# Activation rows of the feed-forward stages at 1024- or 1152-byte steps, at a fixed distance from the weights

### What does this kernel compute?

```python
def swiglu(u, w_gate, w_up, w_down):                 # block 1, both layers, hidden width 2816, 256 tokens
    return (jax.nn.silu(u @ w_gate) * (u @ w_up)) @ w_down

def sq_relu_mlp(x, w1, w2):                          # block 2, both layers, hidden width 4096, 272 tokens
    h = jax.nn.relu(x @ w1)
    return (h * h) @ w2

h = h + swiglu(rms_norm(h, g_ffn[layer]), ...)       # stages gu0/dn0, gu1/dn1 of the kernel
h = h + sq_relu_mlp(rms_norm_2(h, mlp_norm[i]), ...) # stages up2/dn2, up3/dn3 (up3/dn3 on the 256 real tokens)
```

### What was edited?

Rows that the four feed-forward stages read get their own layouts: a base, an offset inside the row, a step from row to row, and the distance from the high to the low part, all in elements of 4 bytes. The step is 256 elements (1024 bytes) for 256 tokens and 288 (1152 bytes) for 272; `uhi_ulo` grows from 4352 to 4736 elements, `ahi_alo` from 17408 to 18560. Other stages keep their rows of 272 in the same two buffers. What is written, read and multiplied stays the same.

```diff
+U_ROWS = {1: (16, 0, 256, 2176), 3: (80, 0, 256, 2176), 5: (16, 0, 288, 2368), 7: (48, 0, 256, 2176)}
+A_ROWS = {'gu0': (48, 0, 256, 8704), 'gu1': (16, 0, 256, 8704), 'up2': (16, 0, 288, 9280), 'up3': (16, 0, 256, 8704)}
...
-        both_u = sb("uhi_ulo", 2 * DC * T, F32R)[:, :].rearrange("p (h c t) -> p h c t", h=2, t=T)
-        uhi, ulo = both_u[:, 0, :, :], both_u[:, 1, :, :]
-        both_t = sb("ahi_alo", 2 * FC2 * T, F32R)
+        u_t = sb("uhi_ulo", 4736, F32R)
+        uhi, ulo = (u_t[:, i * DC * T:(i + 1) * DC * T].rearrange("p (c t) -> p c t", t=T) for i in range(2))
+        both_t = sb("ahi_alo", 18560, F32R)
...
+        def rows_of(t, layout, chunks, n):
+            base, inner, step, lo = layout
+            two = t[:, 0:2 * lo].rearrange("p (h x) -> p h x", h=2)[:, :, base:base + chunks * step]
+            return two.rearrange("p h (c t) -> p h c t", t=step)[:, :, :, inner:inner + n]
+        def u_rows(k):
+            return rows_of(u_t, U_ROWS[k], DC, T if k == 5 else SEQ)
+        def u_part(k, part, m, cols):
+            if k in U_ROWS:
+                return u_rows(k)[:, part, m, :]
+            return (uhi, ulo)[part][:, m, cols]
+        def a_rows(name):
+            return rows_of(both_t, A_ROWS[name], FC2 if name[:2] == "up" else FC1, T if name == "up2" else SEQ)
-        def hidden_at(t, at, cols):
-            w = cols.stop - cols.start
+        def hidden_at(name, part, at, cols):
+            base, inner, step, lo = A_ROWS[name] if name in A_ROWS else (0, cols.start, T, FC2 * T)
+            w, first = cols.stop - cols.start, part * lo + base + inner + at.c * step
...
-                pe.matmul(dst, hi, both[:, :, c0 + i, FIRST], start=first and i == 0, stop=end, skip_group_check=True)
-                mm = pe.matmul(dst[:, 0:SEQ], lo, both[:, 0, c0 + i, FIRST], start=False, stop=end, skip_group_check=True)
+                pe.matmul(dst, hi, both[:, :, c0 + i, :], start=first and i == 0, stop=end, skip_group_check=True)
+                mm = pe.matmul(dst[:, 0:SEQ], lo, both[:, 0, c0 + i, :], start=False, stop=end, skip_group_check=True)
...
-            act.activation(uhi[:, m, cols], h[:, m, cols], ACT.Copy, scale=u_gain(k, name, m)).then_inc(u_hi, 1)
+            act.activation(u_part(k, 0, m, cols), h[:, m, cols], ACT.Copy, scale=u_gain(k, name, m)).then_inc(u_hi, 1)
...
-                            wide_mm(pe, n0 + (j * per + u), bank[(b0 + j).mod(4)][:, :], both, u * DC, min(DC, kc - u * DC), u == 0, u == per - 1,
+                            wide_mm(pe, n0 + (j * per + u), bank[(b0 + j).mod(4)][:, :], a_rows(HIDDEN[name]), u * DC, min(DC, kc - u * DC), u == 0, u == per - 1,
...
-                        wide_mm(pe, n0 + j, bank[(b0 + j).mod(4)][:, :], both_u, 0, DC, True, True, x)
+                        wide_mm(pe, n0 + j, bank[(b0 + j).mod(4)][:, :], u_rows(norm), 0, DC, True, True, x)
```

More of the change, by code:

```diff
@@ L181, in program @@
         wlo = sb("wlo", RING * UNIT, F32R)[:, :].rearrange("p (s n) -> p s n", s=RING)
-        both_u = sb("uhi_ulo", 2 * DC * T, F32R)[:, :].rearrange("p (h c t) -> p h c t", h=2, t=T)
-        uhi, ulo = both_u[:, 0, :, :], both_u[:, 1, :, :]
-        both_t = sb("ahi_alo", 2 * FC2 * T, F32R)
+        u_t = sb("uhi_ulo", 4736, F32R)
+        uhi, ulo = (u_t[:, i * DC * T:(i + 1) * DC * T].rearrange("p (c t) -> p c t", t=T) for i in range(2))
+        both_t = sb("ahi_alo", 18560, F32R)
         ahi_t, alo_t = both_t[:, 0:FC2 * T], both_t[:, FC2 * T:2 * FC2 * T]
-        both = both_t[:, :].rearrange("p (h c t) -> p h c t", h=2, t=T)
         ahi = ahi_t.rearrange("p (c t) -> p c t", t=T)
@@ L277, in chunk_at @@
             return scr[:, bass.ds(at.it * (at.m * T) + (first + at.c * T + cols.start), w)]
-        def hidden_at(t, at, cols):
-            w = cols.stop - cols.start
+        def rows_of(t, layout, chunks, n):
[13 more added lines that the diff above has]
+            w, first = cols.stop - cols.start, part * lo + base + inner + at.c * step
             if at.it is None:
-                return t[:, at.c * T + cols.start:at.c * T + cols.stop]
-            return t[:, bass.ds(at.it * (at.m * T) + (at.c * T + cols.start), w)]
+                return both_t[:, first:first + w]
+            return both_t[:, bass.ds(at.it * (at.m * step) + first, w)]
         bank = [ctx.enter_context(nc.psum_tensor(f"bank{i}", [P, 512], F32)) for i in range(8)]
@@ L442, in norm_dve @@
             dve.wait_ge(u_hi, 8 * k + m + 1)
-            dve.scalar_tensor_tensor(out=ulo[:, m, cols], in0=h[:, m, cols], scalar=u_gain(k, name, m),
-                                     in1=uhi[:, m, cols].bitcast(F32), op0=ALU.mult,
+            dve.scalar_tensor_tensor(out=u_part(k, 1, m, cols), in0=h[:, m, cols], scalar=u_gain(k, name, m),
+                                     in1=u_part(k, 0, m, cols).bitcast(F32), op0=ALU.mult,
                                      op1=ALU.subtract).then_inc(u_lo, 1)
@@ L515, in x2_dve @@
                                      op0=ALU.mult, op1=ALU.mult).then_inc(x2_done, 1)
+        HIDDEN = {"dn0": "gu0", "dn1": "gu1", "dn2": "up2", "dn3": "up3"}
         def resid_pe(pe, name, kc, cols, x, wide=False):
@@ L528, in group @@
                         if wide:
-                            wide_mm(pe, n0 + (j * per + u), bank[(b0 + j).mod(4)][:, :], both, u * DC, min(DC, kc - u * DC), u == 0, u == per - 1,
+                            wide_mm(pe, n0 + (j * per + u), bank[(b0 + j).mod(4)][:, :], a_rows(HIDDEN[name]), u * DC, min(DC, kc - u * DC), u == 0, u == per - 1,
                                     x if wait_x else None)
                             continue
-                        unit_mm(pe, n0 + (j * per + u), dst, ahi[:, u * DC:, :], alo[:, u * DC:, :], cols,
+                        hi, lo = (a_rows(HIDDEN[name])[:, i, u * DC:, :] for i in range(2))
+                        unit_mm(pe, n0 + (j * per + u), dst, hi, lo, cols,
                                 chunks=min(DC, kc - u * DC), first=u == 0, last=u == per - 1,
@@ L582, in group @@
                     if wide:
-                        wide_mm(pe, n0 + j, bank[(b0 + j).mod(4)][:, :], both_u, 0, DC, True, True, x)
+                        wide_mm(pe, n0 + j, bank[(b0 + j).mod(4)][:, :], u_rows(norm), 0, DC, True, True, x)
                     else:
-                        unit_mm(pe, n0 + j, bank[(b0 + j).mod(4)][:, 0:width(cols)], uhi, ulo, cols, x=x)
+                        unit_mm(pe, n0 + j, bank[(b0 + j).mod(4)][:, 0:width(cols)], u_rows(norm)[:, 0], u_rows(norm)[:, 1], WHOLE, x=x)
                     if it is None and j == 0:
@@ L610, in hi @@
                 act.wait_ge(evac, (c.times(2) + (BSTART[name] + 2)).value())
-                act.activation(hidden_at(ahi_t, c, cols), mval[:, j % 2, cols], ACT.Copy).then_inc(a_hi, 1)
+                act.activation(hidden_at(name, 0, c, cols), mval[:, j % 2, cols], ACT.Copy).then_inc(a_hi, 1)
             def pair(g):
@@ L663, in swiglu_pool @@
                     pool.wait_ge(a_hi, (i + 1).value())
-                    pool.tensor_tensor(hidden_at(alo_t, At(j, it, 2), cols), mval[:, j, cols],
-                                       hidden_at(ahi_t, At(j, it, 2), cols).bitcast(F32), ALU.subtract).then_inc(a_lo, 1)
+                    pool.tensor_tensor(hidden_at(name, 1, At(j, it, 2), cols), mval[:, j, cols],
+                                       hidden_at(name, 0, At(j, it, 2), cols).bitcast(F32), ALU.subtract).then_inc(a_lo, 1)
         def sqrelu_pe(pe, name, cols, norm, wide=False):
@@ L676, in sqrelu_act @@
                     act.wait_ge(evac, (b0 + (j + 1)).value())
-                    act.activation(hidden_at(ahi_t, At(j, it, 4), cols), gate[:, j % 2, cols], ACT.Square).then_inc(a_hi, 1)
+                    act.activation(hidden_at(name, 0, At(j, it, 4), cols), gate[:, j % 2, cols], ACT.Square).then_inc(a_hi, 1)
         def sqrelu_wide_act(act, name, cols):
@@ L682, in hi @@
                 act.wait_ge(evac, (c + (BSTART[name] + 1)).value())
-                act.activation(hidden_at(ahi_t, c, cols), gate[:, j % 2, cols], ACT.Square).then_inc(a_hi, 1)
+                act.activation(hidden_at(name, 0, c, cols), gate[:, j % 2, cols], ACT.Square).then_inc(a_hi, 1)
             def group(g, it):
@@ L725, in sqrelu_pool @@
                     pool.wait_ge(a_hi, (i + 1).value())
-                    pool.tensor_tensor(hidden_at(alo_t, At(j, it, 4), cols), mval[:, j % 2, cols],
-                                       hidden_at(ahi_t, At(j, it, 4), cols).bitcast(F32), ALU.subtract).then_inc(a_lo, 1)
+                    pool.tensor_tensor(hidden_at(name, 1, At(j, it, 4), cols), mval[:, j % 2, cols],
+                                       hidden_at(name, 0, At(j, it, 4), cols).bitcast(F32), ALU.subtract).then_inc(a_lo, 1)
         VFIRST = {"sv": 0, "bv": 4, "dv": 12, "fv": 14}
```

### What does the profiler show before the change?

The page is one execution under the profiler, slowest core; times in us unless marked ns, Lnnn a source line. Parts: engine busy times, 40 slices in busy tenths (PEclk is TensorE's granted clock), DMA queues, the critical chain, the costliest instruction groups (busy, mean ns, idle before and its releaser), DMA issues.

```text
span 1260.3 us, 25346 instructions
## 1 busy us (share of the span) xinstructions
PE 1242.8 (99%) x8630; PEld 1126.9 (89%) x8630; DVE 885.1 (70%) x1558; ACT 768.3 (61%) x1487; POOL 447.9 (36%) x413
## 2 busy tenths in 40 slices
PE   8999999999999999999999899999999999999998
PEld 8988888888988988888889699999999889888887
DVE  5687887776576678778799975555447666877654
ACT  6566777765455677776566864444446776655433
POOL 2011477731000177761133037760001220688200
PEclk9999999999999999999999999999999999999999
DMA  7542566566655456667555055565556443666664
GB/s 263 186 138 83 180 192 194 186 217 203 219 174 160 147 186 184 192 179 234 166 168 150 26 162 182 174 181 179 173 162 196 152 131 105 185 193 186 206 192 154
DMA packets 65904, 218.65 MB, mean 173 GB/s; under 512 B 9168, under 2 KB 13472, under 8 KB 65696
## 3 DMA queue, kind: packets, MB, share of 16 engines
q1 hardware_dynamic: 63488, 210.99, 54.6%
q10 hardware_dynamic: 2336, 6.58, 1.7%
HBM read 214.04 MB, written 1.08 MB: 171 GB/s over the span
## 4 chain that ended last, share of the span: by engine, by line
PE 70%; DVE 11%; issue 8%; POOL 6%; ACT 4%; DMA 1%; SPq 0%; POOLq 0%; ACTq 0%; DVEq 0%
PE bank L377 19%; PE bank L361 11%; PE bank L363 10%; PE bank L362 10%; PE bank L378 10%; DVE wlo L345 3%; POOL scratch L660 3%; DVE uhi_ulo L443 1%; POOL ahi_alo L664 1%; POOL scratch L662 1%; PE bank L1034 1%; ACT whi L340 1%; PE bank L1019 1%; DVE scratch L652 1%; ACT ahi_alo L611 1%
## 5 line engine op out<-in xcount | busy, mean ns | idle before, releaser
L345 DVE TENSOR_TENSOR wlo<-raw,whi 128x1024 fp32r<-128x1024 f32 x390 | 502.2, 1299 | 161.1 <-ACT whi L340 159.9
L340 ACT ACTIVATE whi<-raw 128x1024 fp32r<-128x1024 f32 x390 | 406.7, 1047 | 176.8 <-PE bank L378 92.0
L377 PE MATMUL bank<-uhi_ulo,whi 128*128 128x512 f32 x960 | 336.5, 394 | 0.8 <-DVE uhi_ulo L443 0.7
L378 PE MATMUL bank<-uhi_ulo,wlo 128*128 128x256 f32 x960 | 269.2, 280 | 0.0
L361 PE MATMUL bank<-uhi_ulo,whi 128*128 128x272 f32 (+1 forms) x808 | 238.6, 295 | 2.2 <-DVE wlo L345 2.1
L363 PE MATMUL bank<-uhi_ulo,wlo 128*128 128x272 f32 (+1 forms) x808 | 231.1, 286 | 0.0
L362 PE MATMUL bank<-uhi_ulo,whi 128*128 128x272 f32 (+1 forms) x808 | 230.3, 285 | 0.0
L377 PEld LDWEIGHTS bank<-uhi_ulo,whi 128*128 128x128 f32 x960 | 180.2, 188 | 42.5 <-DVE uhi_ulo L443 1.7
L377 PE MATMUL bank<-ahi_alo,whi 128*128 128x512 f32 x608 | 212.4, 393 | 0.0
L378 PEld LDWEIGHTS bank<-uhi_ulo,wlo 128*128 128x128 f32 x960 | 180.4, 188 | 0.1
L378 PE MATMUL bank<-ahi_alo,wlo 128*128 128x256 f32 x608 | 170.5, 280 | 0.0
(11 more groups left out here) (319 smaller groups left out, 1784.0 us busy)
## 6 DMA issues: line engine op xcount, KB each, us to landing
raw<-stream SPq DMA_DIRECT2D x390, 512.0 KB, 3.7
scratch<-decay ACTq DMA_DIRECT2D x8, 416.0 KB, 3.6
scratch<-relh ACTq DMA_DIRECT2D x8, 384.0 KB, 3.6
scratch<-scratch SPq DMA_DIRECT2D x60, 34.0 KB, 2.6
constants<-consts SPq DMA_DIRECT2D x1, 1300.0 KB, 10.8
h<-xT SPq DMA_DIRECT2D x4, 256.0 KB, 4.5
out<-h SPq DMA_DIRECT2D x8, 128.0 KB, 3.8
raw<-stream SPq DMA_DIRECT2D x2, 256.0 KB, 4.7
```

The lines of the kernel that those rows point to most:

```text
L340: act.activation(whi[:, s, 0:w], raw[:, s, 0:w], ACT.Copy).then_inc(w_hi, 1)
L345: dve.tensor_tensor(wlo[:, s, 0:w], raw[:, s, 0:w], whi[:, s, 0:w].bitcast(F32), ALU.subtract).then_inc(w_lo, 1)
L377: pe.matmul(dst, hi, both[:, :, c0 + i, FIRST], start=first and i == 0, stop=end, skip_group_check=True)
L378: mm = pe.matmul(dst[:, 0:SEQ], lo, both[:, 0, c0 + i, FIRST], start=False, stop=end, skip_group_check=True)
```

### How long did it take before?

| what | value |
|---|---|
| median of 3 runs | 1262.85 us (1262.64 to 1263.06) |
| span of the profiled execution | 1260.3 us (its own time is not printed) |
| TensorE matmul busy | 1242.8 us (99%) |
| TensorE weight load busy | 1126.9 us (89%), overlaps the matmuls |
| VectorE / ScalarE / GpSimd busy | 70% / 61% / 36% |
| granted TensorE clock, mean | 0.997 of full speed |
| DMA | 218.65 MB, mean 173 GB/s |

### Faster or slower?

Change in run time: +0.38%.

The changed kernel takes 1267.29 us (median of 9 runs, 1264.96 to 1268.75); the kernel before took 1262.62 us beside it (9 runs, 1261.09 to 1263.06). The ratio is 1.0038, 95% interval 1.0029 to 1.0048: slower by 0.4%. The profiled execution took 1267.52 us, its span is 1265.7 us.

The account below looks back on a forecast made before the run. The prediction took TensorE to bound the kernel where the change acts; 6 us gained on wide pairs and perhaps 1 us in the 272-token stages gave about 1256 us, range 1240 to 1266.

Parts of the forecast that it names:

- TensorE bounds these stages: Feed-forward stages: TensorE 100% busy in whole stretches; eight wide matmuls of a gate/up stage follow without idle time.
- a layout acts only through its rate: No instruction added or removed; moving rows can act only through the rate at which TensorE reads them.
- the addresses matter by about ten nanoseconds a pair at most: Wide pairs: the eight distances, 64 to 512 modulo 512 bytes, differ by about ten ns at most.
- the neighbouring 350 and 360 ns: Times read for neighbouring wide pairs, against a mean of 346 ns for the five ahead of them.
- the 272-token stages, with three matmuls to a chunk, may add 1 us of gain: 272-token stages: their 512 triples of matmuls may add 1 us to the gain.
- a constant distance therefore can choose one of eight, worth some 4 ns a pair: Wide stages: holding one of eight distances gains some 4 ns on each of 1,568 pairs, 6 us.
- The strongest way to the other side: Wide stages: fixed distance is a slow one in every chunk, 5 ns a pair, giving 1271 us; chance of slower 0.15.
- The 45 us that the prediction named as the most a layout could return: Wide stages: 349 ns a pair against 320 needed, 29 ns over 1,568 pairs, at most 45 us.
- the 320 ns from which the prediction counted: Time a wide pair would need: 768 columns at 2.4 per ns, against 349 ns measured.

### Why was the prediction wrong?

The main cause: the change holds every activation row at 64 bytes modulo 128 from its weight tile. In the six stages with 256 tokens, where a pair of wide matmuls (512 and 256 columns) multiplies one chunk of 128 features, the pairs settled at 353.3 ns with that alignment in every chunk; the old rows of 1088 bytes, passing through eight distances, took 349.1 on average. 4.2 ns more on each of 1,568 pairs are 6.6 us; in the trace these stages lost 6.4 us, the 272-token stages won 1.4, and the median rose by 4.7, from 1262.62 to 1267.29 us. Two runs show it from both sides. With only the wide stages' rows put back the kernel took 1260.23 us against 1261.60 for the kernel before, with 349.0 to 349.2 ns a pair. With only the alignment changed, from 64 modulo 128 to 32 bytes at the same step of 1024, it took 1258.71 us against 1262.02, with 346.7 ns a pair.

Point by point:

- That TensorE bounds these stages, and that a layout acts only through its rate, was right: it was 100% busy at a granted clock of 1.00 (2.4 GHz) in a window of gu0 and dn0 in both traces, and did 568 matmuls in 100 us in place of 575. No wait was added.
- That the addresses matter by about ten nanoseconds a pair at most was nearly right, though the neighbouring 350 and 360 ns that it read are 348 and 355 in the unrounded starts: the eight chunks of a unit (eight weight tiles) differ by 13.3 ns (344.2 to 357.5), and alignments held constant by 6.6 (346.7 to 353.3).
- That the 272-token stages, with three matmuls to a chunk, may add 1 us of gain came out: 1.4 us. That was luck, since no row bore on it. These stages gained with all their rows at 64 bytes modulo 128 too (375.6 ns a chunk in dn2, 378.3 before), so that alignment cost the wide pairs alone; whether another would serve these stages better was not tried.
- The step that failed: "a constant distance therefore can choose one of eight, worth some 4 ns a pair". The size was right and the sign was not: the loss is 4.2 ns a pair. The prediction assumed that each distance has a time of its own and that the choice would fall on a fast one, with no row for either. A chunk's time among seven others is not its time among its like: the first chunk of a unit, 64 bytes from its weights, was the fastest before (344 ns), and held in every chunk, 64 bytes gave 353 ns. The trace before could have warned of it: in dn0, a down stage, the chunk at 64 bytes took 344 ns at the stage's start and 349 or 350 ns wherever it followed a unit of only six chunks. The strongest way to the other side, "the fixed distance is one of the slow ones, in every chunk, 5 ns a pair", is what happened, at 4.2 ns; its price of 1271 us was too high in the main because it left out the 1.4 us that the 272-token stages gained and stood on 5 ns.
- The 45 us that the prediction named as the most a layout could return, 29 ns on each pair, was no estimate of what it would return. The best alignment tried stands at 346.7 ns, still 27 above the 320 ns from which the prediction counted; no layout tried here touches those 27.

Left open: what in TensorE or in its reads makes the time depend on the alignment. That it belongs to rows and weights together is supported by the run in which both moved by 96 bytes: four of six stages kept 353 ns and none went to the 346.7 ns of rows lying there. The two that went to 348.9 ns show that the same layout can settle into more than one rhythm, and so do the first six pairs of gu0 in the changed kernel, at 348.7 ns. So 64 bytes modulo 128 let the pairs be slow but do not force it; what tips them is not shown. The two stages were 2.2 us shorter than in the changed kernel, and the spread of that kernel's runs, 1264.96 to 1268.75 us, may come from such a choice; it was not tried. Nor is 128 bytes a period that always holds: at 0 bytes from the weights a pair took 353.2 ns, at 128 bytes 351.1.

The Trainium skill, "TensorE: Matmul & The Clock Gate", section "Wait — 56ns, not 53.3ns?", gives back-to-back matmuls as N / 2.4 GHz plus about 2.5 ns each, for a pair of 512 and 256 columns an estimate of 325 ns. This case does not agree for its float32r matmuls, 346.7 to 353.3 ns at a constant distance, and the measurement decides.

### What carries over to other kernels?

Where TensorE is 100% busy at full clock, read the steps between starts, not the durations, and by the place in the loop: a pattern that repeats with the tile index hints at an effect of addresses, and it can be seen before anything is changed. Do not take the time of one alignment out of a mix of them for the time that it will have when it is held (344 ns became 353 here); try the alignments themselves, several in one run, one for each stage, and look whether a stage keeps its rate after a pause. And set a layout by its alignment to the weights as much as by its step: 1024 bytes with the rows 32 bytes from the weights was 0.3% faster than the kernel before, and the same step at 64 was 0.4% slower.

### What did the runs show of the hardware that was not expected?

Wide pairs settle into rhythms that repeat to about a nanosecond: 1.06 us for three pairs at 64 modulo 128 bytes from the weights, 2.08 us for six at 16, 32 and 160 bytes, 3.14 us for nine in two stages of the kernel with 96 bytes of padding. The mean steps of these rhythms (353.3, 346.7, 348.9 ns) are the same in gate/up and down stages, which read from two different buffers.

Moving only the second half of the moving operand by 16 bytes took 6.4 ns off a pair (353.2 to 346.8 ns in up3), about as much as moving both halves did in dn3 (353.3 to 346.7).

The Trainium skill, "SBUF — State Buffer", section "Who interferes with whom", has TensorE's two read ports, for the moving operand and for weight loads, independent, and says that TensorE waits on no one. No run here shows whether these ports have a part in the time; what the runs show is that TensorE's rate changes by 2%, from 353.3 to 346.7 ns a pair, with the bytes between rows and weights.
